# Storing each megabyte of weights as two halves of 4 KB rows and reading it in 4 KB packets

## The chip, the cores and the metric

The kernel runs on the 8 NeuronCores of one Trainium2 chip. All cores run the same program on their own eighth of the tokens, with no exchange between them; each has its own copy of the weights in DRAM. The time is device microseconds (us) of the slowest core.

## What is computed

One block of a decoder for 512 tokens with a model width of 1024, all in float32:

```
h = rms_norm(x)
q, k, v, g_ret, u_val, u_gate, gate_a, gate_b = split(h @ w_in)      # 1024 x 4608
a = retention_branch(q, k, v, g_ret, gn_g, w_ret_proj)
b = conv_branch(u_val, u_gate, ..., w_conv_proj, b_conv_proj)
x = x + (sigmoid(gate_a) * a + sigmoid(gate_b) * b) @ w_out
hn = rms_norm(x)
x = x + peer_ffn(hn, w_query, sub_keys, u_tab, v_tab)                # 8 heads x 16 experts a token
return rms_norm(x)
```

The last sum, `peer_ffn`, picks 128 of 16384 experts for each token; each has a row of 1024 numbers in `u_tab` and one in `v_tab`. For 64 tokens a core gathers 8192 such pairs of rows, 8 KB a pair.

## The kernel before

**Two stages, one DMA system.** In the first stage (to about 120 us) the dense part runs from weights that are streamed once from DRAM: 34 tiles of 1 MB, each a `[128, 2048]` float32 block of the DRAM tensor `weights`, so one partition's share is one run of 8 KB. In the second stage 62 indirect DMAs of GpSimd (line 844) and four half-sized ones (line 854) gather the experts' rows, 128 pairs of 1 MB in all each time, into 8 slots of `rows`; VectorE takes the dot products (line 1173) and TensorE the weighted sums (line 635).

**Order of the weights.** SyncE (SP) issues every weight load in a fixed order, `LOADS`: Q, UV (2), UG (2), K, GR (2), GA (4), RO (2), GB (4), PA (2), PB (2), WO (4), and QT0 to QT3 (2 each). A tile goes to a slot of SBUF given by `LOAD_SLOT`; a slot that was used before is waited for first (`LOAD_AFTER`, the `done` in `load`), and this wait stands in SP's own order, so that later loads queue behind it. TensorE waits for a tile just before its first use (`weights_in`). Its order of work is Q, a row broadcast (line 475), UV, the transposes of three windows of x (line 456), two small products for the rotary tables (line 482), UG, K, then GR and the rest.

**The start.** SP first issues the left half of the last window of x (ACT issues the right half), the parameters `prm` (128 rows of 624 bytes), and then the tile of Q in two DMAs: columns 0 to 1023 (line 357) and columns 1024 to 2047 (line 358). Each of the two reads 4 KB from every 8 KB row: it takes every other 4 KB of the same megabyte. Behind them stand UV's two tiles, the rotary table, the other three windows of x (rows of 4 KB, lying one behind the other), the constants, UG and so on.

**The second stage begins** when the first eight experts' numbers are known (`take_experts(0)`), and GpSimd issues the first gather. The tiles of QT2 and QT3, and whatever else is late in SP's queue, share the DMA engines with it.

Of the kernel before, what the change touches and what calls it, by code (L numbers as in the profile page):

```python
# [18 lines left out]
P = 128  # L19
CORES = 8  # L20
SEQ = 512
T = SEQ // CORES
WT = SEQ // P
D = 1024
# [102 lines left out]
LOAD_SLOT = [0, 1, 2, 3, 4, 5, 6, 7, 8, 9, 0, 1, 2, 3, 4, 5, 10, 11, 8, 9, 0, 1, 6, 7, 12, 13, 2, 3, 4, 5, 0, 1, 6, 7]  # L127
# [7 lines left out]
def last_read(slot):  # L135

    return max((load for load, w in zip(LOADS, LOAD_SLOT) if w == slot), key=JOB_AT.get)
# [26 lines left out]
def build(nc, xw, weights, table, keys, consts, params, rowp, rope, out):  # L164
# [3 lines left out]
    def at(name, shape, kb, dt=F32):  # L168
        return nc.alloc_sbuf_tensor_at(name, shape, dt, offset=base + int(kb * KB))
# [24 lines left out]
    wslot = [at(f"wslot{w}", [P, 2 * DC * P], kb) for w, kb in enumerate(SLOT_KB)]  # L194
# [96 lines left out]
    def wide(ap):  # L291
        return ap.rearrange("p a b -> p (a b)")
# [5 lines left out]
    def sem(name):  # L298
        return ctx.enter_context(nc.semaphore(name))
# [5 lines left out]
    x_right_in, q_left_in = sem("x_right_in"), sem("q_left_in")  # L305
    w_in = [sem(f"w_in{i}") for i in range(len(SLOT_KB))]
# [24 lines left out]
    def done(eng, job):  # L331

        eng.wait_ge(pe_done, JOB_AT[job] + 1)
# [11 lines left out]
    @block.sync  # L345
    def _(sp):
        def load(i):
            if LOAD_AFTER[i] is not None:
                done(sp, LOAD_AFTER[i])
            sp.dma_start(wslot[LOAD_SLOT[i]][:, :], weights[i]).then_inc(w_in[LOAD_SLOT[i]], 16)  # L350

        def load_x(tt):
            sp.dma_start(xr[:, tt, :], xw[tt * P:(tt + 1) * P, :]).then_inc(x_in[tt], 16)

        sp.dma_start(xr[:, WT - 1, 0:HD], xw[SEQ - P:SEQ, 0:HD]).then_inc(x_in[WT - 1], 16)
        sp.dma_start(prm[:, :], params).then_inc(prm_in, 16)
        sp.dma_start(wslot[0][:, 0:D], weights[0][:, 0:D]).then_inc(q_left_in, 16)
        sp.dma_start(wslot[0][:, D:], weights[0][:, D:]).then_inc(w_in[0], 16)
        load(1)
        load(2)  # L360
        sp.dma_start(thin_rope[:, :], rope).then_inc(rope_in, 16)
        for tt in range(WT - 1):
            load_x(tt)
        sp.dma_start(cst[:, P:], consts).then_inc(cst_in, 16)
        for i in range(3, 6):
            load(i)
        for i in range(6, FIRST_LOAD["RO"] + 2):
            load(i)
        sp.dma_start(thin_rows[:, :], rowp).then_inc(rowp_in, 16)
        for i in range(FIRST_LOAD["GB"], FIRST_LOAD["QT0"] + 2):  # L370
            load(i)
        done(sp, last_read(W_SLOTS - 1))
        sp.dma_start(wide(keyT[:, :, :]), keys).then_inc(key_in, 16)
        for i in range(FIRST_LOAD["QT1"], len(LOADS)):
            load(i)
        sp.wait_ge(fin_done, 1)
        sp.dma_start(out[:, 0:2 * P], x1[:, 0:2 * P]).then_inc(out_done, 16)
        sp.wait_ge(out_done, 16)
# [943 lines left out]
```

## Time and profile before

| | us |
|---|---|
| median of 3 runs | 334.15 (334.05 to 334.19) |
| the profiled execution | 337.49 |
| its span, slowest core (core 2) | 335.8 |
| spans of all cores | 332.0 to 335.8 |
| TensorE matmul busy | 265.4 (79%) |
| VectorE busy | 184.1 (55%) |

The span is from the first to the last instruction of one core; 1.7 us of the profiled execution lie around it. A core moves 106.89 MB through its 16 DMA engines: 39.10 MB on q1 (SP's queue, weights and x) and 67.11 MB on q0 (GpSimd's gathers). The first thing to look at is the DMA line of the page, in 40 slices of 8.4 us: it stands at 9 (90% or more) nearly throughout. An engine's share counts the time for which a packet of its is under way, so a share near 1 says that work was always queued, and the GB/s beside it say how fast that work went.

### The profile page before, as it was taken

Reading aid. Unit: us, or ns where it says so; the run is one execution under the profiler, and the core shown is the slowest. Engines: PE = TensorE matmul, PEld = TensorE weight load, DVE = VectorE, ACT = ScalarE, POOL = GpSimd, SP = SyncE. Lnnn points to the kernel's source line nnn. Section 1 sums busy time; section 2 is a strip of 40 time slices with the busy share of each in tenths; the row PEclk is TensorE's granted clock in tenths of the full one; section 3 lists DMA queues with packets and bytes.
Section 4 is the critical chain, followed back from the end, with each engine's and each line's share of the span. In section 5 each row is a group of like instructions: output and inputs, shape, how many; then the busy total and the mean of one; then the engine's idle time right before and its main releaser. Section 6 shows DMA issues by size and latency. Waiting matters only on the chain.

```text
span 335.8 us, 4612 instructions; the slowest of 8 cores (332.0 to 335.8 us)
## 1 busy us (share of the span) xinstructions
PE 265.4 (79%) x1604; PEld 128.3 (38%) x1604; DVE 184.1 (55%) x708; ACT 56.7 (17%) x114; POOL 75.5 (22%) x98
## 2 busy tenths in 40 slices
PE   8899999999999888857595797577786668658663
PEld 6898744688345534312232132111321112212110
DVE  2205499991411285788556874688444344444363
ACT  3242004024500331230004000030000000000003
POOL 2000036000030045132322233422422423233300
PEclk9879999999999988599979787977858977798599
DMA  6999999999999989999999999999999999999981
GB/s 171 277 343 329 333 341 332 330 339 332 333 329 338 327 280 322 331 333 338 335 332 339 327 335 336 346 321 332 339 331 325 347 335 334 344 338 340 317 288 39
DMA packets 16066, 106.89 MB, mean 318 GB/s; under 512 B 1798, under 2 KB 2310, under 8 KB 3756
## 3 DMA queue, kind: packets, MB, share of 16 engines
q0 software_dynamic: 9504, 67.11, 59.5%
q1 hardware_dynamic: 6252, 39.10, 35.4%
q10 hardware_dynamic: 288, 0.39, 0.3%
q8 instruction: 13, 0.21, 0.2%
q14 instruction: 9, 0.07, 0.1%
HBM read 106.33 MB, written 0.26 MB: 317 GB/s over the span
## 4 chain that ended last, share of the span: by engine, by line
PE 43%; DMA 38%; DVE 12%; issue 3%; ACT 2%; POOL 1%; SPq 0%; DVEq 0%; ACTq 0%
DMA rows<-table,idx 34%; PE psum L422 10%; PE psum L635 6%; DVE rows L1173 6%; PE psum L410 5%; PE psum L518 4%; PE psum L492 4%; DMA wslot<-weights 4%; PE psum L437 3%; PE psum L626 2%; PE psum L543 1%; PE psum L507 1%; PE psum L616 1%; DVE picked L1121 1%; POOL rows L844 1%
## 5 line engine op out<-in xcount | busy, mean ns | idle before, releaser
L1173 DVE SCALAR_TENSOR_TENSOR rows<-rows,psum 128x1024 f32<-128x1024 f32 x64 | 78.2, 1221 | 63.1 <-DMA rows<-table,idx 51.1
L626 PE MATMUL psum<-hsplit,sel 64*128 64x512 f32 x256 | 51.2, 487 | 54.1 <-DVEq L872 51.8
L844 POOL DMA_INDIRECT rows<-table,idx x62 | 58.8, 949 | 150.4 <-PE psum L635 118.4
L635 PE MATMUL psum<-rows,wide_w 128*32 128x512 f32 x512 | 82.1, 769 | 1.4 <-DVE wide_w L1186 0.7
L626 PEld LDWEIGHTS psum<-hsplit,sel 64*128 64x128 f32 x256 | 21.8, 207 | 98.1 <-DVEq L872 85.0
L786 ACT ACTIVATE ge<-dots 128x2 f32<-128x2 f32 (+1 forms) x34 | 6.9, 203 | 157.5 <-DVE rows L1173 153.3
L635 PEld LDWEIGHTS psum<-rows,wide_w 128*32 128x32 f32 x512 | 15.6, 128 | 44.0 <-issue 29.7
L942 DVE SCALAR_TENSOR_TENSOR cacc<-cpad,prm,cacc 128x64 f32<-128x64 f32 x120 | 30.2, 329 | 0.1
L410 PE MATMUL psum<-xT,wslot 128*128 128x96 f32 (+1 forms) x160 | 21.6, 303 | 1.1 <-DMA wslot<-weights 1.1
L410 PEld LDWEIGHTS psum<-xT,wslot 128*128 128x128 f32 x160 | 21.3, 219 | 2.1 <-DMA wslot<-weights 1.3
L422 PE MATMUL psum<-wslot,hT 128*64 128x512 f32 (+1 forms) x96 | 18.0, 524 | 0.0
L1186 DVE TENSOR_TENSOR wide_w<-ge,gm 128x16 f32<-128x16 f32 (+1 forms) x34 | 6.4, 188 | 17.7 <-ACT ge L786 17.0
L422 PE MATMUL psum<-wslot,hnT 128*64 128x256 f32 x128 | 15.9, 398 | 0.1
L827 POOL TENSOR_TENSOR ktmp<-kraw,cs 128x512 f32<-128x512 f32 x4 | 5.3, 1354 | 46.8 <-ACT kraw L685 46.8
L518 PE MATMUL psum<-scm,xr 128*128 128x256 f32 x64 | 14.0, 379 | 0.0
L492 PE MATMUL psum<-xT,wslot 128*128 128x512 f32 x32 | 13.9, 594 | 0.0
L518 PEld LDWEIGHTS psum<-scm,xr 128*128 128x128 f32 x64 | 12.2, 190 | 1.7
L422 PEld LDWEIGHTS psum<-wslot,hnT 128*64 128x64 f32 x128 | 9.5, 143 | 7.7 <-issue 4.2
L837 POOL CAST sel<-pair 128x64 fp32r<-128x64 f32 x16 | 2.9, 236 | 36.4 <-issue 36.4
L1121 DVE SCALAR_TENSOR_TENSOR picked<-cst,pf,cande 128x54 bf16<-128x54 f32 (+1 forms) x56 | 10.7, 256 | 0.0
L422 PEld LDWEIGHTS psum<-wslot,hT 128*64 128x64 f32 x96 | 6.7, 137 | 9.2 <-issue 8.1
L492 PEld LDWEIGHTS psum<-xT,wslot 128*128 128x128 f32 x32 | 6.0, 190 | 7.2 <-issue 7.2
(184 smaller groups left out, 228.0 us busy)
## 6 DMA issues: line engine op xcount, KB each, us to landing
wslot<-weights SPq DMA_DIRECT2D x33, 1024.0 KB, 20.7
xr<-xw SPq DMA_DIRECT2D x3, 512.0 KB, 16.0
wslot<-weights SPq DMA_DIRECT2D x2, 512.0 KB, 7.8
keyT<-keys SPq DMA_DIRECT2D x1, 1024.0 KB, 13.4
rows<-table,idx POOLq DMA_INDIRECT x62
xr<-xw SPq DMA_DIRECT2D x1, 256.0 KB, 4.4
xr<-xw ACTq DMA_DIRECT2D x1, 256.0 KB, 4.6
cst<-consts SPq DMA_DIRECT2D x1, 173.0 KB, 16.6
```

What stands on the lines that cost most here:

```text
L410: mm = pe.matmul(b[:, t * n:(t + 1) * n], w[:, c, :], rhs[:, c, :], start=(c == 0), stop=(c == DC - 1))
L422: mm = pe.matmul(b[half * T:(half + 1) * T, 0:n], lhs(c), w[:, q, half * n:(half + 1) * n], start=(c == 0), stop=(c == chunks - 1))
L437: mm = pe.matmul(b[half * T:(half + 1) * T, 0:2 * P], lhs(c), w[:, half * HD + piece * 2 * P:half * HD + (piece + 1) * 2 * P], start=(fres ...
L492: mm = pe.matmul(b, w[:, c, :], xT[:, c, :], start=(c == 0), stop=(c == DC - 1))
L518: mm = pe.matmul(b[:, j * H * T:(j + 1) * H * T], xr[:, mt, c * P:(c + 1) * P], scm[:, mt, :], start=(mt == 0), stop=(mt == WT - 1))
L626: mm = pe.matmul(psum[:, BANK["BC", g][half], :], sel[tok, g % NT, :], hsplit[tok, part, :], start=(part == 0), stop=(part == 1))
L635: mm = pe.matmul(psum[q * 32:(q + 1) * 32, ACC, :], wide_w[:, g % Z_SLOTS, th, NT - 1 - n:NT - 1 - n + T // 2], rows[:, slot, 1, half * HD ...
L786: act.activation(ge[:, batch.start:batch.stop], dots[:, batch.start:batch.stop], ACT.Gelu).then_inc(gelu_done, 1)
L844: pool.indirect_dma_start(rows[:, g % G_SLOTS, :, :].rearrange("p a d -> p (a d)"), None, table, bass.IndirectOffsetOnAxis(idx[:, g // SNT ...
L942: ins = dve.scalar_tensor_tensor(cacc[:, ch, :], src, PR("dww", ch * TAPS + k), cacc[:, ch, :], ALU.mult, ALU.add)
L1121: n_k = step(dve.scalar_tensor_tensor(picked[:, k, 0:n], C("iota")[:, 0:n], pf[:, s, k:k + 1], cande[:, s, 0:n], ALU.is_equal, ALU.mult, a ...
L1173: dve.scalar_tensor_tensor(u, u, 1.0, psum[:, b:b + 2, :].rearrange("p b d -> p (b d)"), ALU.mult, ALU.mult, accum_out=dots[:, g:g + 1]).t ...
```

## The change

On the host every megabyte `[128, 2048]` is stored as two halves of `[128, 1024]`, first all the left halves of the rows, then all the right ones. The kernel's view puts the numbers into SBUF where they were before. One partition's share of a tile is now two runs of 4 KB that lie 512 KB apart, and a load has 256 packets of 4 KB in place of 128 of 8 KB. The two DMAs of Q's tile keep their 128 packets of 4 KB each, but each now reads 512 KB that lie in one piece. What SP issues, its order and its waits stay as they are, and so does everything on the other engines; the gathers, the keys and x are not touched.

```diff
@@ @block.sync
         def load(i):
             if LOAD_AFTER[i] is not None:
                 done(sp, LOAD_AFTER[i])
-            sp.dma_start(wslot[LOAD_SLOT[i]][:, :], weights[i]).then_inc(w_in[LOAD_SLOT[i]], 16)
+            sp.dma_start(wslot[LOAD_SLOT[i]][:, :].rearrange("p (a d) -> p a d", a=2), weights[i].rearrange("(a q) (b d) -> (q b) a d", a=2, b=2)).then_inc(w_in[LOAD_SLOT[i]], 16)
...
-        sp.dma_start(wslot[0][:, 0:D], weights[0][:, 0:D]).then_inc(q_left_in, 16)
-        sp.dma_start(wslot[0][:, D:], weights[0][:, D:]).then_inc(w_in[0], 16)
+        sp.dma_start(wslot[0][:, 0:D], weights[0, 0:T, :].rearrange("p (a d) -> (p a) d", a=2)).then_inc(q_left_in, 16)
+        sp.dma_start(wslot[0][:, D:], weights[0, T:, :].rearrange("p (a d) -> (p a) d", a=2)).then_inc(w_in[0], 16)
@@ kernel(), on the host
+    def in_halves(w):
+
+        return w.reshape(-1, P, 2, D).transpose(0, 2, 1, 3).reshape(-1, P, 2 * D)
...
-        "weights": np.concatenate(every, axis=0),
+        "weights": in_halves(np.concatenate(every, axis=0)),
```

## Rows read from the trace of the kernel before

**Rows 1.** The page's DMA lines, the two large queues and the chain's shares.

```profile
DMA  6999999999999989999999999999999999999981
GB/s 171 277 343 329 333 341 332 330 339 332 333 329 338 327 280 322 331 333 338 335 332 339 327 335 336 346 321 332 339 331 325 347 335 334 344 338 340 317 288 39
q0 software_dynamic: 9504, 67.11, 59.5%
q1 hardware_dynamic: 6252, 39.10, 35.4%
PE 43%; DMA 38%; DVE 12%; issue 3%; ACT 2%; POOL 1%; SPq 0%; DVEq 0%; ACTq 0%
```

**Rows 2.** Stretches: us, busy per engine (instructions), granted clock, DMA share, GB/s; core 2.

```profile
60.00:100.00 40.00, 39.46 (x242) 25.69 (x240) 20.85 (x89) 10.71 (x20) 2.91 (x16) 1.00 1.00 332
130.00:300.00 170.00, 120.10 (x728) 39.83 (x726) 102.62 (x410) 17.89 (x43) 50.37 (x54) 0.85 0.99 334
```

**Rows 3.** The same view of 4 to 8 us; cores 0, 1, 2, 3 and 7.

```profile
4.00:8.00 4.00, 3.63 (x16) 2.84 (x15) 1.25 (x2) 2.63 (x4) 0.00 (x0) 1.00 0.97 231
...
4.00:8.00 4.00, 4.00 (x19) 3.53 (x18) 1.67 (x4) 3.72 (x4) 0.00 (x0) 1.00 0.82 115
...
4.00:8.00 4.00, 3.62 (x20) 2.81 (x19) 1.60 (x4) 2.71 (x4) 0.00 (x0) 1.00 0.87 207
...
4.00:8.00 4.00, 4.00 (x19) 3.51 (x18) 1.67 (x4) 3.71 (x4) 0.00 (x0) 1.00 0.81 215
...
4.00:8.00 4.00, 3.30 (x18) 2.55 (x17) 1.38 (x2) 2.41 (x3) 0.00 (x0) 1.00 0.90 194
```

**Rows 4.** The same view where UV's tiles land, 12 to 20 us; core 2.

```profile
12.00:16.00 4.00, 2.85 (x23) 2.66 (x21) 1.52 (x4) 0.00 (x0) 0.00 (x0) 0.87 0.98 303
16.00:20.00 4.00, 4.00 (x20) 4.00 (x20) 0.35 (x1) 0.00 (x0) 0.00 (x0) 0.50 0.94 306
```

**Rows 5.** The chain that ended last, core 2's start, and its timeline at 15.22 us.

```profile
2.65 12.53 DMA wslot<-weights
...
15.22 10.50 PE psum L410 x64
25.72 2.62 PE psum L456 x24
28.34 1.91 PE psum L482 x4
30.25 7.32 PE psum L410 x64
...
15.22 1.17 PE L410 MATMUL psum<-xT,wslot 128*128 128x96 f32 x4 [1.15 <-DMA wslot<-weights]
```

**Rows 6.** The same chain on core 1, with TensorE's idle time there from the timeline.

```profile
7.88 18.78 DMA wslot<-weights
...
26.79 7.36 PE psum L410 x64
...
26.79 0.88 PE L410 MATMUL psum<-xT,wslot 128*128 128x96 f32 x6 [0.73 <-DMA wslot<-weights]
```

**Rows 7.** Stretches while x's 4 KB rows arrive, 18 to 24 us; cores 0 and 7.

```profile
18.00:24.00 6.00, 5.97 (x54) 5.77 (x54) 1.30 (x3) 2.35 (x5) 0.00 (x0) 1.00 1.01 366
...
18.00:24.00 6.00, 6.00 (x56) 5.89 (x54) 2.02 (x4) 3.41 (x6) 0.00 (x0) 1.00 1.05 351
```

**Rows 8.** Stretches while the last gathers' 4 KB rows arrive; core 2.

```profile
320.00:322.00 2.00, 1.65 (x16) 0.69 (x20) 0.75 (x4) 0.20 (x1) 0.00 (x0) 1.00 0.97 291
322.00:324.00 2.00, 1.91 (x20) 0.48 (x16) 1.09 (x3) 0.20 (x1) 0.00 (x0) 1.00 0.98 330
```

**Rows 9.** SP's weight loads by tile: ns min/median/max of an issue, first and last start.

```profile
L350 SPq DMA_DIRECT2D wslot<-weights x33: 327/547/4754, 2.6 to 109.6; - x33
```

**Rows 10.** GpSimd's first gather in the timeline, cores 1 and 2.

```profile
118.17 1.13 POOL L844 DMA_INDIRECT rows<-table,idx  x1 [24.71 <-DVE idx L1141]
...
121.59 1.14 POOL L844 DMA_INDIRECT rows<-table,idx  x1 [24.70 <-DVE idx L1141]
```

**Rows 11.** Queues from 118 to 128 us (packets, MB, share), core 1, then core 2.

```profile
q1 hardware_dynamic: 235, 1.65, 49.6%
q0 software_dynamic: 268, 2.02, 49.0%
...
q1 hardware_dynamic: 249, 1.75, 49.0%
q0 software_dynamic: 146, 1.12, 39.5%
```

**Rows 12.** The same from 122 to 128 us, core 2.

```profile
q1 hardware_dynamic: 62, 0.38, 15.7%
```

## The prediction, made before the changed kernel had run

> **What bounds the kernel now.** I read the page's DMA lines first. From the second slice to the thirty-eighth the 16 DMA engines are busy for 90% or more of all but one slice, and the rate lies around 335 GB/s [rows 1]. The reader is to see that this rate is the same in both stages: 332 GB/s while weights stream in packets of 8 KB, 334 while random 8 KB rows are gathered [rows 2]. So the kernel is one stream of 106 MB, and it ends some time after the last byte: 67.11 MB of gathers at 0.334 MB/us are 201 us by themselves, and the weights' queue has 39.10 MB [rows 1].
>
> The chain of waits gives 43% to PE and 38% to DMA [rows 1], which seems to speak against this. Look at where: from 60 to 100 us TensorE is busy for 39.46 of 40 us [rows 2] while the DMA engines are full too. Both are at their limit in the first stage, with ten slots of SBUF between them. TensorE's side decides when the experts' numbers are known and the first gather goes out, at 118.17 us on core 1 and 121.59 on core 2 [rows 10]. The DMA side decides how much of the weights is still to come then: from 118 to 128 us q1 moves 1.65 and 1.75 MB beside the gathers [rows 11], 5 us of the whole stream's time. What ends last on a typical core (core 1) is therefore the DMA stream, and on a core whose TensorE was late (core 2) it is partly the start of the gathers, since there the DMA share of both queues is 88.5% in those 10 us and not 98.6% [rows 11].
>
> The place that is not at its limit is the start. From 4 to 8 us the engines are 81 to 97% busy, but the rate is 231, 115, 207, 215 and 194 GB/s on the five cores shown [rows 3]; over all eight cores the mean is 188. There Q's two half tiles are read, every other 4 KB, beside small rows of `prm`. Neighbouring cores trade places (231 with 115), as if they shared something whose sum is about 350 to 420, half of what they get later. The chain of core 2 waits for weights until 15.22 us [rows 5], and that of core 1 until 26.79 us [rows 6].
>
> **The change, part by part.** *Q's two halves without gaps.* Their 1.05 MB take 5.6 us at 188 GB/s, and would take 3.1 at 335: 2.5 us is the upper bound of the gain. The lower bound is nothing, if the start is slow for another reason. Between them I go by 12 to 16 us, where whole 8 KB rows of UV's tiles arrive at 303 GB/s [rows 4], at a time that is still not steady: 3.5 us for the 1.05 MB, less some for `prm`, which stays. I take 1.8 us off the stream, and everything behind it in SP's order lands 1.8 us earlier.
>
> *Packets of 4 KB in the other 33 loads.* 34.6 MB at 334 GB/s are 104 us. The trace of before has 4 KB packets in two places. While x's rows arrive, which are direct loads of SP that lie in one piece, the rate is 366 and 351 GB/s on the cores shown [rows 7], and 352 as a mean of the eight: 5% above 335, which would be 5 us less. While the last gathers' halves arrive it is 291 and 330 [rows 8], with the queue running out, 7% less as a mean, which would be 8 us more. The form of the new loads is that of x (the same queue, rows one behind another), so I go nearer to x, but that stretch is short and falls into a restless time: I take 2% faster, 2 us less. [...]
>
> *Issue.* SP issues twice the descriptors for a load. An issue takes 547 ns in the median and up to 4754 ns where its queue is full [rows 9]; the queue's room seems to be counted in descriptors, so it will fill earlier and SP will stand longer in a load. Behind it stand only SP's later loads, in the same order, and while it stands the engines have work, so I cost it at nothing. If that cover were gone (the room left being less than what the engines eat while SP waits for a slot), the price would be idle DMA time, visible as a share under 0.9 before 110 us.
>
> *What TensorE gains.* Core 1 stood idle for 0.73 us before UG's tile landed [rows 6]; core 2 for 1.15 us before UV's first tile [rows 5]. An earlier stream removes these and no more, because behind them stand products that follow each other without a gap [rows 5]. So the first gather moves up by 0.7 to 1.2 us.
>
> *The sum.* On a typical core the end of the weights moves up by 1.8 + 2.0 = 3.8 us. There are 5 us of weights beside the gathers there [rows 11], so the whole 3.8 us reach the end of the stream. On a core whose gathers began late, only what is removed at the gathers' start counts: 1.15 us from TensorE, and the 0.38 MB of weights that it moves from 122 us on beside the first gathers [rows 12], 1.1 us at 334 GB/s, which would then be there already. The slowest core sets the time: core 2 goes from 335.8 to 333.5, core 1 from 334.2 to 330.4. The profiled execution goes from 337.49 to 335.2, and the same 2.3 us off the median of 334.15 give **331.9 us**. The median stands 3.3 us below the profiled execution; I move only the difference over.
>
> **The rivals.** *A, the stream gets wholly faster.* If the weights come at x's 352 GB/s, their end moves up by 1.8 + 5 = 6.8 us, more than is left beside the gathers. Then the start of the gathers is the bound on all cores, and the late cores gain their full 1.2 + 2.2 us or so, with the typical ones at 4 to 5: 330.2 us. For it speaks that all eight cores show more than 340 GB/s in x's stretch; against it that the stretch is 6 us long.
>
> *B, the start is slow because it is a start,* and not because of the gaps: then the halves gain nothing, and UV's 303 GB/s [rows 4] shows that even whole rows are slow there. If 4 KB packets go at the same rate as well, nothing moves: 334.1 us. That the change does not do what it says is in this case too.
>
> *C, slower: every packet costs something of its own,* and twice as many of them lower the steady rate. Its place is the 104 us of the weights. It decides from the point where this loss exceeds the 1.8 us of the start: a rate below 328 GB/s in the middle of the first stage. Not much cover stands against it: TensorE uses the tiles nearly as they land (0.73 us idle already [rows 6]), and what is late is moved beside the gathers, byte for byte. At 320 GB/s, 4% less, it is 4.5 us more for the weights, less 1.8: 336.5 us. For it speaks the tail's 291 and 330 [rows 8]. The Trainium skill (DMA: Bandwidth & Descriptors, Why small descriptors are slow (HBM only)) also names a fixed cost of each packet, of about 3 cycles beside one cycle for every 32 bytes; by that, an estimate, a 4 KB packet of 128 such cycles loses 2.3% to it and an 8 KB packet 1.2%, and the difference would be 1.2 us on the stream, less than the start's gain.
>
> **How the numbers follow.** Forecast (start faster, steady rate within some 3%): 0.45, from 330.8 to 333.4. A: 0.20, 329 to 331. B: 0.17, 333.5 to 334.7. C: 0.18, 334.8 to 338. The measurement can tell about 0.2%, 0.67 us, from no change, so faster means below 333.5 and slower above 334.8. Faster: 0.45 + 0.20, and 0.03 of B, 0.68; same 0.14; slower 0.18. The range is to hold 8 in 10: it leaves out half of C (0.09) and a part of A (0.07), from 329.6 to 336.0.
>
> **What would show it.** In the profile after, the stretch from 4 to 8 us should show about 270 GB/s or more as a mean of the cores; if it stays near 190, the gaps were not the cause. From 60 to 100 us the rate should be 335 to 345 and the DMA share 1.0; 352 says A, under 328 says C. UV's wait on core 2 should end before 14.5 us, and the wait for UG's tile should be gone. From 118 to 128 us q1 should move about half as much as before on a typical core. If q1 is empty there and the time still has not moved, the start of the gathers was the bound everywhere. The prediction would also be wrong if TensorE's clock fell in other places than before: core 2 was granted 0.50, the lower of the two levels (1.2 and 2.4 GHz), from 16 to 20 us, just after TensorE had been busy for only 2.85 of 4 us [rows 4], and its UV took 10.50 us where UG's like number of products took 7.32 [rows 5]. Such a fall costs 3.2 us on its core, more than any term above; fewer waits for weights may spare it, but I count on nothing there.

## The result and the profile after

| | before | after |
|---|---|---|
| median, us | 334.1 (333.86 to 334.19, 4 runs) | 336.2 (335.48 to 336.77, 4 runs) |
| ratio to before | | 1.0063, 95% interval 1.0039 to 1.0087 |
| the profiled execution | 337.49 | 335.48 |

The change makes the kernel 2.1 us slower, 0.63%. The forecast was 2.3 us faster, and the time lies 0.2 us outside the range.

The two profiled executions do not show this: the one after is shorter than the one before. The one after is the shortest of the four runs of its median; the one before is none of the runs of its own median, and 3.3 us above it. Even the gathers, which the change does not touch, run at 336.1 GB/s in the profile after and at 333.5 in the one before (130 to 300 us, means of the cores). So the two do not stem from like conditions, and 0.6% is less than what lies between them. The profile after is read for what moved inside it; rates are compared further down, between profiles in which the gathers run alike.

The page after (slowest core 5), the lines that answer to [rows 1]:

```profile
DMA  6999999999999999999999999999999999999981
...
DMA packets 20290, 106.89 MB, mean 320 GB/s; under 512 B 1798, under 2 KB 2310, under 8 KB 12204
...
q0 software_dynamic: 9504, 67.11, 59.7%
q1 hardware_dynamic: 10476, 39.10, 35.9%
...
DMA 45%; PE 38%; DVE 8%; issue 3%; POOL 3%; ACT 1%; SPq 1%; POOLq 0%; DVEq 0%; ACTq 0%
```

q1 has 4224 packets more (33 loads of 128) for the same 39.10 MB, so the kernel does what the change says. The chain has moved from PE to DMA: 45% DMA, where it was 38% with PE first. SP's loads (ns min/median/max of an issue) and the chain of core 1 at the start, answering to [rows 9] and [rows 6]:

```profile
L350 SPq DMA_DIRECT2D wslot<-weights x33: 367/2462/5877, 2.7 to 106.6; - x33
```

```profile
7.31 19.16 DMA wslot<-weights
26.61 7.36 PE psum L410 x64
```

An issue now takes 2462 ns in the median where it took 547. That fits a queue whose room is counted in packets, though no run shows the room itself. It costs nothing here: the last issue starts at 107.4 us as a mean of the cores in both profiles, and the DMA line has no gap. UG's tile is waited for on core 1 until 26.61 us where it was 26.79; as a mean of the cores it lands at 26.8 us and not at 27.0. So the start gained 0.2 us, not 1.8.

### The profile page after: what moved, and what is told of

Its sections match the earlier page's. It is cut to its first block, busy times and chain, and to the rows that moved or that the text cites. A ratio compares the mean times of both kernels' runs of the same rounds, so it can differ in the third digit from the quotient of the medians.

```text
span 333.7 us, 4612 instructions; the slowest of 8 cores (332.1 to 333.7 us)
## 1 busy us (share of the span) xinstructions
PE 263.1 (79%) x1604; PEld 125.2 (38%) x1604; DVE 184.5 (55%) x708; ACT 56.9 (17%) x114; POOL 74.9 (22%) x98
## 3 DMA queue, kind: packets, MB, share of 16 engines
q1 hardware_dynamic: 10476, 39.10, 35.9%
## 4 chain that ended last, share of the span: by engine, by line
DMA 45%; PE 38%; DVE 8%; issue 3%; POOL 3%; ACT 1%; SPq 1%; POOLq 0%; DVEq 0%; ACTq 0%
DMA rows<-table,idx 35%; PE psum L422 9%; PE psum L635 6%; DMA rows<-table,last_idx 5%; DMA wslot<-weights 5%; DVE rows L1173 4%; PE psum L518 4%; PE psum L492 4%; PE psum L410 3%; PE psum L437 3%; PE psum L626 3%; POOL rows L844 2%; PE psum L543 1%; PE psum L507 1%; DVE picked L1121 1%
## 5 line engine op out<-in xcount | busy, mean ns | idle before, releaser
L626 PE MATMUL psum<-hsplit,sel 64*128 64x512 f32 x256 | 53.1, 502 | 54.7 <-DVEq L872 54.3
L410 PE MATMUL psum<-xT,wslot 128*128 128x96 f32 (+1 forms) x160 | 18.7, 276 | 0.3
L410 PEld LDWEIGHTS psum<-xT,wslot 128*128 128x128 f32 x160 | 18.2, 192 | 1.7 <-issue 1.4
L422 PE MATMUL psum<-wslot,hnT 128*64 128x256 f32 x128 | 15.1, 383 | 0.1
L1121 DVE SCALAR_TENSOR_TENSOR picked<-cst,pf,cande 128x54 bf16<-128x54 f32 (+1 forms) x56 | 10.7, 256 | 0.0
L884 DVE TENSOR_TENSOR xT<-psum,prm 128x512 f32<-128x512 f32 x8 | 5.5, 691 | 7.3 <-DMA prm<-params 6.3
```

What stands on the lines that cost most here:

```text
L410: mm = pe.matmul(b[:, t * n:(t + 1) * n], w[:, c, :], rhs[:, c, :], start=(c == 0), stop=(c == DC - 1))
L422: mm = pe.matmul(b[half * T:(half + 1) * T, 0:n], lhs(c), w[:, q, half * n:(half + 1) * n], start=(c == 0), stop=(c == chunks - 1))
L626: mm = pe.matmul(psum[:, BANK["BC", g][half], :], sel[tok, g % NT, :], hsplit[tok, part, :], start=(part == 0), stop=(part == 1))
L1121: n_k = step(dve.scalar_tensor_tensor(picked[:, k, 0:n], C("iota")[:, 0:n], pf[:, s, k:k + 1], cande[:, s, 0:n], ALU.is_equal, ALU.mult, a ...
```

## The experiments

The runs below were made in four groups (their labels begin with e, f, g and h), each on a chip of its own. The kernel before takes 337.4, 337.5, 337.0 and 337.7 us on the four. Ratios are to it, within each group and so on one chip. The diffs are excerpts.

### The kernel before once more

> The kernel before once more, for a profile taken on the same chip as those beside it. The profiled execution of before that stands ahead of the prediction took 337.49 us, 3.3 us above its median; its slowest core had lost TensorE's clock early. Both theories expect a ratio of 1.000 within 0.002 and a profiled execution near 334 to 335 us; what it adds is a set of rows that the other profiles can be read against.

Measured: 1.0004 (0.9980 to 1.0027), and the profiled execution 337.04 us. The ratio is as expected and the time is not. As all four chips give 337 us, it is the 334.1 us of the runs beside the prediction that stand apart; on which chip they ran is not recorded, and why they are 1% shorter stays open. The profile that stands ahead of the prediction (337.49 us) fits the four chips better than its own median. The 3.3 us between the two, which I carried over as an offset, were therefore mostly not the clock that core 2 had lost: the next core's span is 335.0 us against core 2's 335.8, so this clock can account for 0.8 us.

### Q's tile alone, and all but Q's tile

```diff
-            sp.dma_start(wslot[LOAD_SLOT[i]][:, :].rearrange("p (a d) -> p a d", a=2), weights[i].rearrange("(a q) (b d) -> (q b) a d", a=2, b=2)).then_inc(w_in[LOAD_SLOT[i]], 16)
+            if i in HALVED:
+                sp.dma_start(wslot[LOAD_SLOT[i]][:, :].rearrange("p (a d) -> p a d", a=2), weights[i].rearrange("(a q) (b d) -> (q b) a d", a=2, b=2)).then_inc(w_in[LOAD_SLOT[i]], 16)
+            else:
+                sp.dma_start(wslot[LOAD_SLOT[i]][:, :], weights[i]).then_inc(w_in[LOAD_SLOT[i]], 16)
```

The diff is against the changed kernel. `HALVED` is {0} for the first run and 1 to 33 for the second, on the host too, and Q's two reads are as before in the second.

> Only Q's tile is stored in halves and read without gaps; all other tiles are whole 8 KB rows as before. Theory 1 (the 4 KB packets of the 33 other loads lower the steady rate of the weights, 333 to 330 GB/s in the profile after): 334.0 us, ratio 1.000, at best 0.5 us faster from the start. Theory 2 (the reordered start costs time, since UV and x land no earlier after the change): the loss of 2.1 us is here, ratio 1.006. My first reasoning (gaps slow the start by 1.8 us) would give 0.995.

> Q's tile as before (whole rows, two reads with gaps); the 33 other tiles in halves with 4 KB packets. Theory 1 (4 KB packets cost rate): the whole loss is here, ratio 1.005 to 1.007, and 60 to 100 us at 330 GB/s. Theory 2 (the start): ratio 1.000.

Measured: Q alone 0.9998 (0.9979 to 1.0017); all but Q 1.0053 (1.0034 to 1.0072). The start is worth at most 0.2%, 0.7 us, either way, and the loss is in the 33 loads of the stream. Q's reads without gaps are in fact faster: from 6 to 8 us the mean rate of the eight cores is 253 GB/s with them and 201 in the kernel before. But from 10 to 12 us it is 309 instead of 359, and UG's tile lands at 26.5 us instead of 27.0 (means of the cores). What the gapless reads win is mostly given back four microseconds later.

### The changed kernel once more

> The changed kernel once more, on the chip of the other experiments. Cost per packet: ratio 1.005 to 1.008, 60 to 100 us at 327 to 330 GB/s beside 335 of the kernel before, and the stream 0.6 to 0.8 MB behind at 118 us.

Measured: 1.0057 (1.0038 to 1.0075), 339.55 us, the same loss on another chip. Now the two kernels can be laid side by side, with the profile of the kernel before from the first group. Stretches (us, busy per engine, granted clock, DMA share, GB/s) and q1's row from 60 to 100 us (packets, MB, share), slowest core (5, then 4); the kernel before:

```profile
12.00:18.00 6.00, 6.00 (x51) 5.86 (x49) 0.58 (x2) 0.00 (x0) 0.00 (x0) 1.00 0.96 281
18.00:24.00 6.00, 6.00 (x56) 6.00 (x55) 1.29 (x2) 2.47 (x5) 0.00 (x0) 1.00 1.01 351
60.00:100.00 40.00, 38.83 (x238) 25.65 (x236) 20.08 (x83) 11.13 (x21) 2.90 (x16) 1.00 1.00 335
...
130.00:300.00 170.00, 129.61 (x734) 42.70 (x734) 102.35 (x412) 18.16 (x44) 48.88 (x53) 0.74 0.99 332
```

```profile
q1 hardware_dynamic: 1836, 13.35, 99.0%
```

and the changed kernel:

```profile
12.00:18.00 6.00, 5.92 (x52) 5.67 (x51) 1.88 (x4) 0.00 (x0) 0.00 (x0) 1.00 0.97 283
18.00:24.00 6.00, 5.91 (x53) 5.80 (x53) 1.65 (x3) 3.25 (x5) 0.00 (x0) 1.00 1.01 343
60.00:100.00 40.00, 38.73 (x246) 25.31 (x246) 18.34 (x74) 10.88 (x21) 2.91 (x16) 1.00 1.00 326
...
130.00:300.00 170.00, 124.10 (x709) 40.29 (x708) 102.02 (x409) 17.90 (x43) 48.38 (x52) 0.80 0.99 334
```

```profile
q1 hardware_dynamic: 3369, 13.00, 99.0%
```

The reader is to see three things. The gathers run alike (130 to 300 us; 332.9 and 333.5 GB/s as means of the cores). From 60 to 100 us the share is 1.00 in both, so no engine stands idle. And the same busy engines move 13.00 MB where they moved 13.35: the stream is 2.6% slower on these cores; from 26 to 118 us, over all eight, it is 326.7 GB/s against 334.4, 2.3%. These two profiles come from two chips, but the kernel with all tiles but Q's in halves, on the chip of the kernel before itself, has 327.3. Over those 92 us this is 0.71 MB, or 2.1 us of the stream. What is late then lies beside the gathers: from 118 to 128 us q1 moves 2.14 MB as a mean of the cores against 1.50, the gathers 1.10 MB against 1.73, and the time is 1.9 us longer. TensorE has one stall that it had not: 1.8 us on one core, for a tile of a query's weights, line 422:

```profile
PEld psum L422 <- DMA wslot<-weights: 1.8, 1, 1.8
```

### Only the four tiles beside the gathers

> Only the four tiles of QT2 and QT3, which meet the first gathers, are stored and read in halves; all others as before. Theory 3 (the DMA engines take a packet of each queue in turn, so 4 KB weights beside 8 KB gathers get half the bytes; the last weights land at 124 to 134 us instead of 124 to 127): if that costs the time, ratio 1.003 to 1.006 here, with 29 of 33 loads as before. Theory 1: 4 of 33 loads, ratio 1.000 to 1.001, although the last weights land as late as after the change.

`HALVED` is 30 to 33 here. Measured: 1.0006 (0.9983 to 1.0029). The last weights' packets start at 127.1 us as a mean of the cores instead of 124.6, and no loss in time is seen. Meeting the gathers in smaller packets is not what costs the 0.53%, since at most 0.29% could lie in it; the 4 of 33 loads would cost 0.06% by the count of packets, too little to be told from nothing.

### Packets of 2 KB

```diff
+            sp.dma_start(wslot[LOAD_SLOT[i]][:, :].rearrange("p (a d) -> p a d", a=4), weights[i].rearrange("(a q) (b d) -> (q b) a d", a=4, b=4)).then_inc(w_in[LOAD_SLOT[i]], 16)
```

> The 33 tiles behind Q's are stored as four quarters of 2 KB rows and read in packets of 2 KB; Q's tile as before. Theory 1 (each packet costs a fixed time of its DMA engine): the kernel with halves had 264 more packets per engine and lost 0.53%, 1.8 us, so 6.8 ns a packet; 792 more cost 5.4 us, ratio 1.016. Theory 4 (what costs is that a partition's pieces lie far apart in DRAM, so that an engine leaps 512 KB at every packet): the leap is 256 KB here and comes three times as often per byte as a leap of the halves; a ratio from 1.005 to 1.010 is as likely as 1.016.

Measured: 1.0246 (1.0216 to 1.0277), 8.3 us more. There are three times the extra packets of the halves. In the rate they cost three times as much: 311.8 GB/s from 26 to 118 us as a mean of the cores, 22.6 below the kernel before, where the halves were 7.7 below. In the time they cost 4.6 times as much (8.3 us against the 1.8 of all tiles but Q's in halves). q1 from 60 to 100 us:

```profile
q1 hardware_dynamic: 6182, 12.28, 99.2%
```

The three rows give a price that fits all of them. 640 engine-microseconds (16 engines, 40 us) times the share, by the packets: 345 ns a packet at a mean of 7271 bytes (with the small semaphore packets), 188 ns at 3859, 103 ns at 1986. The first two make a line of 46 ns per 1000 bytes and 10.5 ns per packet, and it gives 102 ns for the third. So, from 8 KB down, a packet costs about 10 ns of its engine beside what it carries. The trace's own records agree: the semaphore packets, of 4 bytes, take 9.0 ns each in this stretch. Whether the price arises in the reading, in the engine or in the writing, no run tells apart. By the rates from 26 to 118 us, 34.6 MB of weights take 2.4 us longer in halves (264 packets more per engine) and 7.5 us in quarters (792 more), which is 9.2 and 9.5 ns a packet. The time grew by 1.8 and 8.3 us: the halves lose a little less than that, the quarters a little more. What divides the two was not separated; in the quarters the first gather also goes out later, at 124.9 us as a mean of the cores where it was 119.3.

The Trainium skill (DMA: Bandwidth & Descriptors, Why small descriptors are slow (HBM only)) has the fixed cost of a packet as about 3 cycles beside one for every 32 bytes; by that, an estimate, the halves would lose 1.2% of rate. The trace shows 2.3%. Kind and sign are right, the size is half, and the measurement decides.

### Halves as two DMAs, without leaps

```diff
+            sp.dma_start(wslot[LOAD_SLOT[i]][:, 0:D], weights[i, 0:T, :].rearrange("p (a d) -> (p a) d", a=2)).then_inc(w_in[LOAD_SLOT[i]], 16)
+            sp.dma_start(wslot[LOAD_SLOT[i]][:, D:], weights[i, T:, :].rearrange("p (a d) -> (p a) d", a=2)).then_inc(w_in[LOAD_SLOT[i]], 16)
```

with TensorE's wait counting both.

> The 33 tiles are stored in halves, and each half is a DMA of its own, so that every DMA reads 512 KB in one piece in packets of 4 KB, as x's do, without leaps. Theory 1 (cost per packet): the loss stays, ratio 1.005 to 1.006, with one more semaphore packet per engine and half. Theory 4 (leaps): ratio 1.000 to 1.002.

Measured: 1.0074 (1.0046 to 1.0102), and 326.0 GB/s from 26 to 118 us as a mean of the cores. The loss stays when each DMA reads 512 KB in one piece, so the leaps of 512 KB between a partition's two runs are not its cause.

### Its control, and a surprise

```diff
+            sp.dma_start(wslot[LOAD_SLOT[i]][0:T, :], weights[i][0:T, :]).then_inc(w_in[LOAD_SLOT[i]], 16)
+            sp.dma_start(wslot[LOAD_SLOT[i]][T:, :], weights[i][T:, :]).then_inc(w_in[LOAD_SLOT[i]], 16)
```

> Layout and packets as before (8 KB), but each of the 33 tiles comes in two DMAs of 64 partitions. This is the control for the run before: it has the second DMA and its semaphore packets, and not the small packets. Both theories: ratio 1.000 to 1.002; what it costs is to be taken off the loss of the two DMAs of halves.

Measured: 1.1434 (1.1391 to 1.1476), 385 us. It cannot serve as a control, and so the cost of the second DMA's semaphore packets stays untold. What it shows instead, q1 from 60 to 100 us, slowest core (0):

```profile
q1 hardware_dynamic: 1403, 9.12, 101.4%
```

The packets that carry weights are those of before (8 KB), but a packet takes 463 ns in the mean and not 345, and the rate is 229 GB/s on this core with every engine busy; over the eight cores the mean is 251, from 229 to 305. Two DMAs for a load do not do this by themselves, as the run above has them too, at 326 GB/s. What is left is that a DMA writes into 64 neighbouring partitions and not into 128. The Trainium skill (SBUF — State Buffer, Door 1: The DMA port swizzle (why `[64,N]` ≈ `[32,N]`)) has partitions 0 to 63 reach only one of the two ports of each cluster, 8 of 16; by that, an estimate, half of 435 GB/s is left, 218. The trace agrees in kind: the slowest cores, at 229 and 230, come near it, but all eight lie above it, one at 305. That the two DMAs of a load overlap there, each at its own ports, would fit, but was not tested.

### Packets of 16 KB

```diff
+            if i in PAIRS:
+                done(sp, max(LOAD_AFTER[i], LOAD_AFTER[i + 1], key=JOB_AT.get)) if LOAD_AFTER[i + 1] is not None else None
+                two = weights[i:i + 2].rearrange("t (q b) d -> (t q) (b d)", b=2)
+                sp.dma_start(wide2[LOAD_SLOT[i]][:, :], two).then_inc(w_in[LOAD_SLOT[i]], 16)
```

> The other direction: 26 of the tiles are stored two and two as 128 rows of 16 KB and read by 13 DMAs of 2 MB into neighbouring slots, in packets of 16 KB. 104 packets per engine fewer than before. Theory 1: 0.7 us faster, ratio 0.998, unless the later landing of a pair's first tile (3 us) makes TensorE wait. Theory 4: ratio 1.000, since whole tiles lay in one piece before too.

Measured: 1.0039 (1.0019 to 1.0060), slower, where both theories had it faster or the same. q1 from 60 to 100 us:

```profile
q1 hardware_dynamic: 1061, 13.32, 99.4%
```

600 ns a packet at a mean of 12554 bytes, where the line above gives 588: larger packets do not bring the stream above 334 GB/s (26 to 118 us, mean of the cores). The price per packet holds from 8 KB down; above 8 KB fewer packets bring nothing. Why the time is 1.3 us longer at the same rate is open. The later landing of a pair's first tile could do it, but the first gather is not later in the trace (119.4 us as a mean of the cores, 119.3 before), which speaks against it. The profiled execution, 337.81 us, is among the shortest of the twelve, so little of the loss can be seen in it.

### Reads with gaps in the steady stream

Columns 0 to 1023 and 1024 to 2047 of whole 8 KB rows as two DMAs, `weights[i][:, 0:D]` and `weights[i][:, D:]`.

> Layout as before; each of the 33 tiles comes in two DMAs, columns 0 to 1023 and 1024 to 2047 of whole 8 KB rows, so that every DMA reads every other 4 KB in packets of 4 KB. Beside the two DMAs of gapless halves (ratio 1.0074) it shows what the gaps cost in the steady stream. Theory 1 (the count of packets alone): ratio 1.0074 within 0.003. My first reasoning (reads with gaps run at half rate, 190 GB/s): far slower, over 1.15.

Measured: 1.0219 (1.0162 to 1.0277), so 1.4% more than the same two DMAs without gaps. Reading every other 4 KB does cost, 318 GB/s against 326 from 26 to 118 us as means of the cores. It is nowhere near the half rate that I had read from the first microseconds.

### Where the start's slowness and x's speed come from

The first of these runs moves only the issue of `prm`, behind Q's two halves.

> The kernel before, with the 128 rows of 624 bytes of prm issued behind Q's two half tiles. It tells whether prm makes the start slow: then 4 to 6 us, which ran at 163 to 172 GB/s in every kernel so far, rises above 220. If the start is slow for the reads of Q with gaps, 4 to 6 us falls into them and stays under 200. In both cases the time stays within 0.3% of before, because the start's bytes were worth 0.0% when Q's tile alone was stored in halves.

Measured: 1.0110 (1.0052 to 1.0168). From 4 to 6 us the mean is 144 GB/s, lower than with `prm` in it (163), so `prm` is not what makes the start slow; Q's reads with gaps are slower still. The expectation of "within 0.3%" was wrong for another reason: VectorE needs `prm` before Q's product. TensorE starts it at 12.7 us as a mean of the cores and not at 10.7. Most of the delay comes after that, from TensorE's clock. Core 4, the kernel before and then this run; Q's product, and two stretches of this run:

```profile
10.60 3.76 PE L410 MATMUL psum<-xT,wslot 128*128 128x64 f32 x32 [1.06 <-DMA wslot<-weights]
...
12.49 7.09 PE L410 MATMUL psum<-xT,wslot 128*128 128x64 f32 x32 [2.44 <-DVE xT L884]
...
12.00:18.00 6.00, 5.51 (x26) 5.51 (x27) 1.04 (x4) 1.46 (x3) 0.00 (x0) 0.52 0.98 297
18.00:24.00 6.00, 6.00 (x30) 6.00 (x30) 1.88 (x4) 3.32 (x6) 0.00 (x0) 0.50 1.03 343
```

Behind the longer idle time (2.44 us) the granted clock stands at 0.50, the lower level, where the kernel before has 1.00, and Q's product takes 7.09 us in place of 3.76. UG's products start 5.9 us later as a mean, and the first gather goes out at 124.6 us and not at 119.3. It shows that the gathers' start is close to being the bound as well: 5.3 us there cost 3.7 us.

The second run puts UG's two tiles ahead of the rotary table and x's three windows.

> The kernel before, with UG's two tiles (8 KB packets) issued ahead of the rotary table and x's three windows (4 KB packets), so that they trade places. It tells why the stretch from 18 to 24 us ran at 342 to 352 GB/s with x in it. If x's packets are fast for what they are: about 335 GB/s or less from 18 to 24 us and about 350 from 24 to 30. If the time is fast for what stood before it (12 to 18 us runs at 297 to 300 GB/s): about 345 from 18 to 24 us again, with UG's 8 KB packets, and 325 to 335 behind it. The kernel's time is expected 1 to 4 us higher, since TensorE waits longer for x; it is no verdict.

Measured, one execution: 341.34 us, 4.4 more than the kernel before there, and the rate went with x: 299 GB/s from 18 to 24 us, 358 from 24 to 30 (means of the cores). TensorE, which now waits for x, is granted 0.53 of its clock from 24 to 30 us, and the first gather goes out at 125.0 us. It is not the time that is fast. But that does not make it the packets of 4 KB. Finer stretches on core 5 of this run:

```profile
20.00:22.00 2.00, 1.31 (x12) 1.15 (x11) 0.56 (x1) 0.00 (x0) 0.00 (x0) 1.00 0.93 312
22.00:24.00 2.00, 0.00 (x0) 0.00 (x0) 0.00 (x0) 0.00 (x0) 0.00 (x0) 1.00 1.01 257
24.00:26.00 2.00, 0.00 (x0) 0.00 (x0) 0.00 (x0) 0.00 (x0) 0.00 (x0) 0.92 1.01 375
26.00:28.00 2.00, 1.18 (x6) 1.18 (x7) 0.03 (x1) 1.14 (x2) 0.00 (x0) 0.50 1.11 379
```

The fast stretch comes right behind a slow one of 257, in which the rotary table (32 rows) and the first rows of x are read. In the kernel before it is the same pair, 281 and then 351 in the rows from 12 to 24 us above: a mean of 316, which is below the steady 335 and not above it. The packets say the same. Taken over all 384 packets of x's three windows (15 to 23 us, means of the cores, profile ahead of the prediction), one takes 192 ns; a 4 KB packet of the changed kernel takes 199 in the steady stream, a difference of 3%.

The last two runs read halves as two DMAs, from another place in DRAM each; from then on the kernel works with wrong numbers, and leaves no work out.

> As the two DMAs of gapless halves, but from GR on (28 tiles) each half is read from one of the four windows of x instead of from weights: the same packets, destinations, queue and order, only another place in DRAM of 2 MB that is read again and again. The weights behind K are therefore wrong numbers; no work is left out. If x's packets were fast (168 ns against 199) for where they lie, 60 to 100 us runs at 345 to 360 GB/s. If they were fast because SP had issued them long before, with room in its queue, it runs at 326 as with the weights.

> The same with the two tiles of GR as the source of all 28 loads (2 MB of the weights' tensor, read again and again, wrong numbers from GA on). If the run with x as source is fast and this one too, a small region that is read again is what counts, and says nothing on x, which is read once. If x is fast and this is not (326 GB/s), it is where x lies in DRAM.

Measured, one execution each: 339.54 and 339.64 us, and 327 GB/s from 60 to 100 us in both as means of the cores, as in the changed kernel. The place in DRAM is not the reason either: x's own rows, in packets of 4 KB, come at the weights' rate when they are read in the steady stream. What remains as a candidate is that x stands behind the rotary table. That the slow rows cause the fast ones, engines catching up while others wait, fits these runs, but no run moved the table away from x, so it stays open.

## Why the prediction was wrong

- **The frame held.** One DMA stream, full in both stages, whose lateness mostly reaches the end: 2.4 us by the rates over all weights and 1.8 to 2.1 us in the time for the halves, 7.5 and 8.3 us for the quarters.
- **"Packets of 4 KB in the other 33 loads" failed, and it decides.** I took 2% faster and it was 2.3% slower, 2.1 us lost by 118 us where 2 us were to be won. The two ends of the bound were given rightly, 5 us less and 8 us more, but I went "nearer to x" for the form of the loads. The row was a stretch of 6 us picked for what it carried, without the slow stretch before it. The tail's 291 and 330 GB/s, given less weight for "the queue running out", had the right sign, though three times the size (7%).
- **"Q's two halves without gaps" failed.** 1.8 us were expected; UG's tile landed 0.4 us earlier with Q's change alone, and the time moved by 0.0% (0.2% at most). The reads did become faster, from 201 to 253 GB/s between 6 and 8 us; the step left out that the stream of the kernel before runs above the steady rate right after its slow start, at 359 GB/s from 10 to 12 us.
- **Issue at nothing** held. SP stands some five times as long in an issue and the share stays 1.0.
- **What TensorE gains** was 0.7 to 1.2 us in the forecast, and it failed with the two steps that it hangs on. The first gather goes out at 120.0 us as a mean of the cores and not at 119.3. Over the five kernels with the stream in packets of 4 KB it lies between 118.8 and 120.4, so it is not shown to be later, but the gain did not come.
- **The slowest core's account** rested on a profiled execution 3.3 us over the median, where only the difference was carried over. That was luck, not a reading: the clock that fell early on core 2 is worth 0.8 of the 3.3 us, and in another profile of the kernel before (337.04 us) the slowest core has the full clock up to 24 us. Where the rest comes from is open.
- **Rival C** is what happened, with a chance of 0.18. It put its turning point at 328 GB/s; the stream came to 326 to 327 in the experiments and to 330 in the profile after (26 to 118 us), where the gathers too ran 0.8% faster. Its price at 320 GB/s was worked out with the start's 1.8 us taken off, which were not gained, so a smaller loss of rate was enough. Its sum is also off by a little: 4.5 less 1.8 us on 334.15 is 336.9 us and not 336.5. In rival A, 1.2 + 2.2 us off give 330.8 us and not 330.2, and the 2.2 us have no row. Neither changes which case came.

## What to carry to other kernels

Where DMA engines are busy throughout, count packets: on this stream each cost about 10 ns of its engine, which made 2.3% of the rate between 8 KB and 4 KB and 7% between 8 KB and 2 KB, and nothing more was to be had above 8 KB. Before a short fast stretch is taken for the speed of what it carries, take the mean with the stretch ahead of it, which may have lent it the speed. And a load that has to be split in two was far better split along columns (0.7% lost, packets of 4 KB) than into 64 neighbouring partitions each (14% lost, packets of 8 KB).

## What the runs showed that was not expected

- One tile in two DMAs of 64 partitions each: 251 GB/s as a mean of the cores instead of 337 (60 to 100 us), and 14% on the kernel, with packets of the same size.
- Packets of 16 KB do not raise the rate over 8 KB: 334 GB/s in both.
- Reads of every other 4 KB cost 2.4% of the rate in the steady stream (318 against 326 GB/s).
- More packets a load make SP stand longer in an issue: the median went from 461 ns to 1472 and 2571 with 256 packets a load (two profiles) and to 2873 with 512, and the DMA engines stayed busy throughout.
- A late product cost more by TensorE's clock than by the wait: Q's product 2.0 us late left TensorE at the lower level for up to 12 us, and UG's products came 5.9 us late.
